# Norms by halves of the tokens, the last unit in pieces, and the final and attention norms in one pass

## The diff under test

The last unit of a stage computes its four output pieces one after the other, and each is signalled on its own; VectorE adds each piece when it is there. Each token half has its own mean, root, reciprocal and diagonal, and TensorE turns the first half while the second is still summed. The mean and epsilon of the first column half are given to the root as its bias. Filler matmuls are 2 (or 10, ahead of the attention norm) and 1 in place of 14 (or 30). VectorE's subtraction for the next weight unit is put between the first two adds, and ScalarE's work after a norm is ordered anew: split first, weight copy and table load later. The final and the attention norm are made in one pass: `tok` takes `h` times the final weight, both are squared, and the attention's root is computed from the two sums; `h` itself is scaled after. The memory is loaded in halves, and its copy `memT` is gone: both layers' splits read PSUM, and the second weight unit is split between them. The sums of lambda and the rotary angles are moved from the end of the first attention into the first feed-forward stage. Below is the diff, cut to its core.

```diff
-            sp.dma_start(tok[:, :, :], mem[0].rearrange("(t p) d -> p t d", p=P)).then_inc(mem_in, 16)
+            for t in range(NT):
+                sp.dma_start(tok[:, t, :], mem[0, P * t:P * t + P, :]).then_inc(mem_in[t], 16)
             load_cols(mem_u[0], MEMPROJ[0][0], MEMPROJ[0][1])
...
-                at = (lambda k, v: v) if name == "fin" else (lambda k, v: norm_at(name, k, v))
-                if name not in ("mix0", "attn", "ffn2"):
+            def scratch(i):
+                return (p_sb, s_sb)[i // 2][:, 2 * (i % 2):2 * (i % 2) + 2, :].rearrange("p a b -> p (a b)")
+            def square(src, i, column, to):
+                return act.activation(to, piece(src, i), ACT.Square, accum_out=ss[:, column:column + 1])
+            def root(name, t, column):
+                act.wait_ge(nrm["sq"], norm_at(name, "sq", 2 * t + 2))
+                act.wait_ge(nrm["sum"], norm_at(name, "sum", t + 1))
+                act.activation(rms[:, t:t + 1], ss[:, column:column + 1], ACT.Sqrt, bias=ss[:, 4 + t:5 + t],
+                               scale=1.0 / D).then_inc(nrm["rms"], 1)
+            def squares(name, src, loaded, added=None):
+                if name not in ("mix0", "ffn2"):
                     preload(ACT.Sqrt)
                 for i in range(2 * NT):
-                    act.wait_ge(ready, 16 if step == 0 else step * (i + 1))
-                    act.activation((p_sb, s_sb)[i // 2][:, 2 * (i % 2):2 * (i % 2) + 2, :]
-                                   .rearrange("p a b -> p (a b)"), piece(src, i),
-                                   ACT.Square, accum_out=ss[:, i:i + 1]).then_inc(n["sq"], 1)
-                act.wait_ge(n["sum"], at("sum", 1))
-                act.activation(rms[:, 0:NT], ss[:, 4:4 + NT], ACT.Sqrt, bias=eps_col[:, 0:1],
-                               scale=1.0 / D).then_inc(n["rms"], 1)
+                    if added is None:
+                        act.wait_ge(loaded[i // 2], 16)
+                    else:
+                        act.wait_ge(added, i + 1)
+                    square(src, i, i, scratch(i)).then_inc(nrm["sq"], 1)
+                    if i % 2 == 1:
+                        root(name, i // 2, i)
...
             act.wait_ge(consts, 6)
-            squares("mem", tok, mem_in, 0)
+            squares("mem", tok, mem_in)
             high(0)
-            high(1)
-            for k in range(KD):
-                if k % 2 == 0:
-                    act.wait_ge(nrm["tr"], norm_at("mem", "tr", k // 2 + 1))
-                act.activation(memT[:, k, :], b2(k // 2)[:, k % 2, :], ACT.Copy).then_inc(nrm["act"], 1)
             act.wait_ge(cols_ok, 1)
-            act.wait_ge(nrm["act"], norm_at("mem", "act", KD))
             for L in range(2):
                 for k in range(KD):
-                    act.activation(memH[L][:, k, :], memT[:, k, :], ACT.Copy, scale=row(ROW[f"mem{L}"] + k))\
+                    b = k // 2
+                    if k % 2 == 0 and L == 0:
+                        act.wait_ge(nrm["tr"], norm_at("mem", "tr", b + 1))
+                    elif k % 2 == 0:
+                        act.wait_ge(mem_sp, 2 * b + 2)
+                    act.activation(memH[L][:, k, :], b2(b)[:, k % 2, :], ACT.Copy, scale=row(ROW[f"mem{L}"] + k))\
                         .then_inc(mem_ok, 1)
-            squares("mix0", h, x_in, 0)
+                if L == 0:
+                    high(1)
+            squares("mix0", h, x_in)
...
-                    squares(name, h, ffn_out[0], 1)
+                    squares(name, h, None, ffn_out[0])
+                    evac_norm(name, ROW[name], 0)
                     high(ffn_u[0] + 3 * FFN_STEPS + 1)
-                    evac_norm(name, ROW[name], 0)
...
-                    if pair_pv(i) is not None:
+                    if pair_pv(i) is not None and i < STEPS:
                         out_high(pair_pv(i))
-                    for u in (finished(i) if i <= STEPS else ()):
+                    elif i == STEPS:
+                        out_high(len(PAIRS) - 1)
+                    for u in finished(i):
                         if u == 9:
                             evac(u)
                         high(unit[u] + 2)
                         if u < 9:
...
+                name = f"ffn{L}"
+                squares(name, h, None, wo_add[L])
+                evac_norm(name, ROW[name])
+                high(wout_u[L][-1] + 2)
+                preload(ACT.Silu)
...
+                silu(f0, 0)
+                hidden_high(1, 0)
                 if L == 0:
                     act.wait_ge(lam_s, 2)
                     act.activation(lamv[:, 2:4], lamv[:, 0:2], ACT.Exp).then_inc(lam_s, 1)
                     act.wait_ge(tab_v, 5)
                     act.activation(cs[:, 0], ang[:, 0], ACT.Sin).then_inc(tab_s, 1)
                     act.activation(cs[:, 1], ang[:, 1], ACT.Sin).then_inc(tab_s, 1)
...
+                    preload(ACT.Silu)
...
-            squares("fin", h, ffn_out[1], 1)
+            preload(ACT.Sqrt)
+            for i in range(2 * NT):
+                act.wait_ge(ffn_out[1], i + 1)
+                square(h, i, i, scratch(i)).then_inc(fin["sq"], 1)
+                act.wait_ge(fin["w"], i + 1)
+                square(tok, i, 8 + i, view(0, 4, 512)[:, i, :]).then_inc(nrm["sq"], 1)
+                if i >= 2:
+                    root("attn", i - 2, 9 + 2 * (i - 2))
+            evac_norm("attn", ROW["attn"])
             high(ffn_u[1] + 3 * FFN_STEPS + 1)
-            squares("attn", h, fin["out"], 1)
-            evac_norm("attn", ROW["attn"])
+            act.activation(rms[:, 2:4], ss[:, 16:18], ACT.Sqrt, bias=eps_col[:, 0:1], scale=1.0 / D)\
+                .then_inc(fin["rms"], 1)
+            act.wait_ge(fin["rstd"], 1)
+            for t in range(NT):
+                act.activation(h[:, t, :], tok[:, t, :], ACT.Copy, scale=rstd[:, 2 + t:3 + t])
...
-            squares("ffn2", h, wo_add[2], 1)
+            squares("ffn2", h, None, wo_add[2])
+            def token_high(t):
+                act.wait_ge(nrm["rstd"], norm_at("ffn2", "rstd", t + 1))
+                act.activation(tokH[t], h[:, t, :], ACT.Copy, scale=rstd[:, t:t + 1]).then_inc(tok_hi, 1)
+            token_high(0)
+            evac_norm("ffn2", ROW["ffn2"])
+            token_high(1)
             preload(ACT.Exp)
-            act.wait_ge(nrm["rstd"], norm_at("ffn2", "rstd", 1))
-            for t in range(NT):
-                act.activation(tokH[t], h[:, t, :], ACT.Copy, scale=rstd[:, t:t + 1]).then_inc(tok_hi, 1)
-            evac_norm("ffn2", ROW["ffn2"])
             act.wait_ge(ro_v, 1)
...
-                n = nrm
-                if name not in ("mem", "mix0"):
-                    keep_busy(30 if name == "attn" else 14, 0)
-                pe.wait_ge(n["diag"], norm_at(name, "diag", 2))
-                for b in range(4):
-                    for j in range(2):
-                        for t in range(NT):
+                for t in range(NT):
+                    if name not in ("mem", "mix0"):
+                        keep_busy(1 if t else 10 if name == "attn" else 2, 4 - first if t else 0)
+                    pe.wait_ge(nrm["diag"], norm_at(name, "diag", t + 1))
+                    for b in range(4):
+                        for j in range(2):
                             k = 2 * b + j
                             mm = pe.matmul(b2(first + b)[:, j, P * t:P * t + P], src[:, t, P * k:P * k + P],
                                            diag(t), start=True, stop=True)
-                    mm.then_inc(n["tr"], 1)
+                        if t == NT - 1:
+                            mm.then_inc(nrm["tr"], 1)
...
+                    for t, half, a_ in ([(t, half, a_) for t in range(NT) for half in range(2) for a_ in range(2)]
+                                        if last else
+                                        [(t, half, a_) for a_ in range(2) for t in range(NT) for half in range(2)]):
                         k = 2 * i + a_
-                        for half in range(2):
-                            mm = passes(bank[4 + 2 * t + half][:, :], x_part(k, slice(P * t, P * t + P)),
-                                        [a[:, a_, 512 * half:512 * half + 512] for a in w],
-                                        k == 0, k == KD - 1)
-                        if k == KD - 1 and t == 0:
-                            mm.then_inc(rows0, 1)
+                        mm = passes(bank[4 + 2 * t + half][:, :], x_part(k, slice(P * t, P * t + P)),
+                                    [a[:, a_, 512 * half:512 * half + 512] for a in w],
+                                    k == 0, k == KD - 1)
+                        if k == KD - 1 and 2 * t + half < 3:
+                            mm.then_inc(rows, 1)
                     mm.then_inc(w_used, 1)
...
             pe.wait_ge(consts, 6)
-            transposes("mem", tok, 0)
             pe.wait_ge(vec_in, 16 * 9)
```

(206 more changed lines are left out.)

62 lines of the change are left out of this document (21 added, 41 removed).

## The computation

```python
def first_block(x, mem, ...):
    h = x
    for i in range(2):
        xn = rms_norm(h, norm_mix[i])
        mn = rms_norm(mem, norm_mem[i])
        mkv = mn @ w_mem_kv[i]
        proj = xn @ (w_in_fox, w_in_moba)[i]
        ...                                     # self attention and attention into the memory
        h = h + heads @ w_out[i]
        hn = rms_norm(h, norm_ffn[i])
        gu = hn @ w_gate_up[i]
        h = h + (jax.nn.silu(gu[..., :D_FF]) * gu[..., D_FF:]) @ w_down[i]
    return rms_norm(h, norm_final)

def second_block(x, positions, ...):
    h = _rms_norm(x, attn_norm_w)
    z = jnp.einsum('btd,dc->btc', h, w_in)
    ...                                         # rotary and differential attention, gates
    x = x + jnp.einsum('btc,cd->btd', merged, w_out)
    h2 = _rms_norm(x, ffn_norm_w)
    return x + _expert_choice_moe(h2, router_w, w_gate, w_up, w_down)
```

## Baseline

| what | before |
|---|---|
| time, median of 3 runs | 1953.06 us (1951.43 to 1953.68) |
| profiled execution, its own time | 1951.2 us |
| its span, first to last instruction | 1949.4 us |
| mean granted TensorE clock | 0.891 of full speed |
| busy share of TensorE, VectorE, ScalarE | 78%, 32%, 27% |
| chain that ended last | TensorE 46%, DMA 43%, VectorE 4%, ScalarE 3% |
| HBM traffic, mean | 277 GB/s; about 427 GB/s in the second half |

### Profiler output for the unedited kernel

One profiled execution on the slowest core, in us unless ns is written; L12 is line 12 of the kernel. 1 busy time (PEld: TensorE's weight loads), 2 busy tenths in 40 slices (PEclk: granted clock), 3 DMA queues, 4 the chain that ended last, 5 costly groups with the idle time before them and its releaser, 6 DMA issues.

```text
span 1949.4 us, 25931 instructions
## 1 busy us (share of the span) xinstructions
PE 1521.6 (78%) x11219; PEld 1032.8 (53%) x11237; DVE 624.6 (32%) x963; ACT 526.5 (27%) x864; POOL 133.8 (7%) x151
## 2 busy tenths in 40 slices
PE   7999999999999997899888656556565655665555
PEld 7888999887999797789564111111111111111111
DVE  4665544665444554445752000000000000000000
ACT  6445343545343556425631000000000000000000
POOL 0251000031000013410200000000000000000000
PEclk9999999999999988999999787887778788787787
DMA  9443555433555443213097999999999999999997
GB/s 270 140 146 121 187 192 178 148 131 128 174 193 177 136 128 112 86 47 130 1 388 316 426 429 427 427 428 427 428 428 427 427 428 427 428 428 428 427 429 324
DMA packets 138528, 542.00 MB, mean 278 GB/s; under 512 B 10061, under 2 KB 103458, under 8 KB 113858
## 3 DMA queue, kind: packets, MB, share of 16 engines
q1 hardware_dynamic: 138386, 540.50, 70.5%
q0 software_dynamic: 48, 0.13, 0.0%
HBM read 539.56 MB, written 1.05 MB: 277 GB/s over the span
## 4 chain that ended last, share of the span: by engine, by line
PE 46%; DMA 43%; DVE 4%; ACT 3%; POOL 2%; issue 1%; SPq 0%; DVEq 0%; ACTq 0%; POOLq 0%
DMA ew<-in_expert_w_up_dram 14%; DMA ew<-in_expert_w_gate_dram 14%; DMA ew<-in_expert_w_down_dram 14%; PE bank L1049 12%; PE bank L1050 11%; PE bank L1051 11%; PE bank L1532 2%; POOL arena L670 1%; PE bank L1555 1%; ACT wH L713 1%; PE bank L1071 1%; PE bank L1133 1%; DVE wL L1576 1%; PE bank L1262 1%; PE bank L1056 1%
## 5 line engine op out<-in xcount | busy, mean ns | idle before, releaser
L1532 PE MATMUL bank<-ew,xeT 128*32 128x512 f32 x2048 | 344.5, 808 | 231.1 <-DMA ew<-in_expert_w_up_dram 123.5
L1576 DVE TENSOR_TENSOR wL<-ring,wH 128x2048 fp32r<-128x2048 f32 x128 | 295.3, 2307 | 285.9 <-ACT wH L713 285.6
L713 ACT ACTIVATE wH<-ring 128x2048 fp32r<-128x2048 f32 x128 | 244.1, 1907 | 310.1 <-PE bank L1051 307.7
L1532 PEld LDWEIGHTS bank<-ew,xeT 128*32 128x32 f32 x2048 | 65.1, 130 | 495.1 <-DMA ew<-in_expert_w_up_dram 207.4
L1049 PE MATMUL bank<-xH,wH 128*128 128x256 f32 x1056 | 303.5, 287 | 4.4 <-DVE wL L1576 4.2
L1050 PE MATMUL bank<-xL,wH 128*128 128x256 f32 x1056 | 300.1, 284 | 0.0
L1051 PE MATMUL bank<-xH,wL 128*128 128x256 f32 x1056 | 300.0, 284 | 0.0
L1555 PE MATMUL bank<-ew,tok 128*32 128x256 f32 x2048 | 164.6, 478 | 111.6 <-DMA ew<-in_expert_w_down_dram 105.4
L1049 PEld LDWEIGHTS bank<-xH,wH 128*128 128x128 f32 x1056 | 203.8, 193 | 10.4 <-issue 8.1
L1050 PEld LDWEIGHTS bank<-xL,wH 128*128 128x128 f32 x1056 | 204.0, 193 | 0.8
L1051 PEld LDWEIGHTS bank<-xH,wL 128*128 128x128 f32 x1056 | 203.8, 193 | 0.0
(11 more groups left out here) (280 smaller groups left out, 1786.8 us busy)
## 6 DMA issues: line engine op xcount, KB each, us to landing
ew<-in_expert_w_gate_dram SPq DMA_DIRECT2D x64, 2048.0 KB, 46.0
ew<-in_expert_w_up_dram SPq DMA_DIRECT2D x64, 2048.0 KB, 46.2
ew<-in_expert_w_down_dram SPq DMA_DIRECT2D x64, 2048.0 KB, 46.6
ring<-in_w_gate_up_dram SPq DMA_DIRECT2D x44, 1024.0 KB, 5.1
ring<-in_w_down_dram SPq DMA_DIRECT2D x22, 1024.0 KB, 4.9
ring<-in_w_in_dram SPq DMA_DIRECT2D x22, 1024.0 KB, 5.2
ring<-in_w_out_dram SPq DMA_DIRECT2D x12, 1024.0 KB, 4.9
ring<-in_w_in_fox_dram SPq DMA_DIRECT2D x10, 1024.0 KB, 8.9
```

Of the source, the lines that this page charges most:

```text
L713: act.activation(wH[:, n % 2, w], ring[:, slot(n), w], ACT.Copy).then_inc(w_hi, 1)
L1532: mm = pe.matmul(bank[half][32 * j:32 * j + 32, :], xeT[:, k, CAP * e:CAP * e + CAP], w_[:, m, 512 * j:512 * j + 512], start=(k == 0), sto ...
L1576: dve.tensor_tensor(wL[:, n % 2, w], ring[:, slot(n), w], wH[:, n % 2, w].bitcast(F32), ALU.subtract).then_inc(w_split, 1)
```

## Timing with the edit

Run time stayed within half a per cent, down by 0.28%.

The changed kernel takes 1948.11 us (median of 10 runs, 1944.12 to 1950.49), the kernel before 1953.33 us in the same series: a ratio of 0.9972, with a 95% interval of 0.9963 to 0.9982. It is faster by 5.2 us, where 11 were forecast. The profiled execution took 1948.7 us, with a span of 1946.9 us and a mean granted clock of 0.885.

What follows compares the result with a forecast made beforehand. TensorE was taken to bound the kernel up to the experts, the weight stream from there. Start -3, ordinary handovers -8, combined norm -3.7 and lambda work +3.7 summed to -11: 1942 us, range 1937 to 1949.

Steps and rivals of the forecast that it cites:

- TensorE sets the pace up to the experts, and what is saved there reaches the end: Whole kernel: TensorE's products bound it before the experts; then the weight stream, waiting for the first expert, passes savings on.
- The start comes 3 us sooner: Start: without the copy of the turned memory, the first product, at 18.64 us, comes some 3 us sooner.
- Four ordinary handovers save 8 us: Four ordinary norms: handover 5.3 for 7.55 us, -9, less about 1 for the weight split between the adds: -8.
- The combined norm takes 8 us, 3.7 less: Combined norm, 667.65 to 679.37: one pass removes a serial chain, 8 us for 11.72, so -3.7.
- The lambda work stalls TensorE by 3.7 us: First feed-forward: lambda sums and angles stand ahead of the fourth unit's split, a stall of +3.7 us.
- The clock falls after each of five handovers: Five handovers: fewer fillers, clock 2.4 to 1.2 GHz, +29 against -11, 1971 us; slower by over 0.2% given 0.06.

## Afterwards

### Why the forecast had the way right and half the size

The change made the kernel 5.2 us faster (1948.11 for 1953.33 us), where 11 were forecast. The main cause of the gain: TensorE turns the first half of the tokens while the second is still summed. With the turning held back until both halves were summed, with as many fillers as before and the rest of the change left in, the kernel took 1953.38 us, 1.0002 of the kernel before, and each of the four ordinary handovers (from a stage's last product to the next stage's first) was 1.37 us longer.

The main cause of the missing half: the combined final and attention norm was to take 8 us and took 10.40. It is 2.35 of the 5.8 us that the forecast had too many, and 1.63 of these are a fall of TensorE's clock that the forecast had put at nothing. What costs the change most, 4.59 us, is the lambda and angle work (small VectorE and ScalarE instructions that the change moved into the first feed-forward), put where the next weight units queue behind it; but 3.7 of that had been counted. With that work moved to a place with room in the same stage the kernel took 1943.84 us, 0.9953 of before, where the change as made has 0.9972.

- **"TensorE sets the pace up to the experts, and what is saved there reaches the end."** Right in kind, but not in full. In the profiles the first product of the router came 5.18 us earlier, the last products on expert weights 4.01 us earlier, and the end 2.5 us, as those last products took 3.41 us for 1.93. Between the router and these products 0.9 to 1.9 us was lost in every profile with short handovers, and nothing where the turning was held back; what takes it is open. That the medians differ by 5.2 us, as the router's product does, is then no proof of this step.
- **"The start comes 3 us sooner."** Mis-sized: 2.07 us in the profile, and 1.03 to 2.35 us in the profiles of six variants that leave the start alone. The transpose of the norm weights now stands first in TensorE's order and waits for a DMA until 10.70 us, though the memory's first diagonal is ready at 6.50 us. That wait was not counted; no run takes it away, so its share is not shown.
- **"Four ordinary handovers save 8 us."** They saved 7.47 us (1.88, 1.56, 1.87 and 2.16). The forecast took the longest, ahead of the router, for all four; they end at 5.42 to 5.45 us, where 5.3 was estimated. Half-turning is 1.37 us of each, measured by taking it away, of which some 0.2 may be the fillers of that run.
- **"The combined norm takes 8 us, 3.7 less."** This step failed most: 10.40 us, 1.35 less. TensorE ran out of fillers, idled 2.35 us, and its granted clock was 0.54 for the next 3.7 us, so the first half's transposes took 3.67 us for 1.95. With 21 fillers in place of 10 the clock stayed at 1.00 and the handover took 8.77 us. Even so the first diagonal came 4.5 us after the last product, behind the passes of VectorE and ScalarE, and the estimate stayed 0.8 us too low. The Trainium skill, "TensorE: Matmul & The Clock Gate", section "HAM oscillation — how this bites in real kernels", tells of an idle wait after which the next work starts at half clock; the trace agrees in kind, with 0.54 granted behind the gap.
- **"The lambda work stalls TensorE by 3.7 us."** The kind was right, the size 4.59, and it came near by two errors that partly cancel: the idle time is 2.86 us and not 3.7, and 1.7 us more, for which the forecast had no term, is lost at a granted clock of 0.68 behind it. The reason given, one split behind 3.5 us of VectorE work, was only half of it: with that split put ahead, a stall of 2.81 us came back at the next unit, through ScalarE's tables and its late weight copy, and the stage stayed at 193.82 us.
- **"The clock falls after each of five handovers" (the way to slower, given little).** It did not fall at the four ordinary ones, where TensorE idles some 0.7 us; it fell at the combined norm and behind the lambda stall. The argument against it, that 1.67 us of idle time had not done it before, said nothing on gaps of 2.4 and 2.9 us. So the sum had no term for the clock, and it cost 1.6 us at the one place and 1.7 at the other.
- **Not forecast at all:** the second block up to its last product took 1.08 us longer in the profile. In the six variants that stretch was 326.5 to 328.9 us, in the kernel before 327.05; the edits do not explain the spread, and it is left open.

By terms, forecast and measured up to the router: start -3 and -2.07, handovers -8 and -7.47, combined norm -3.7 and -1.35, lambda work +3.7 and +4.59, second block 0 and +1.08, others 0 and +0.04. Every one missed on the same side, and half of 11 us was gone.

### What to carry to other kernels

Splitting a norm by halves pays through TensorE, which takes its work in the program's order: what it can do for the first half (here 16 transposes, 1.95 us) no longer stands behind the second half's sums. Before moving small work into a "free" stage, look on every engine it uses at what queues behind it, above all the next weights' preparation; the same work a little later can be free (here ScalarE's table loads, 17 us later in the stage). When a shorter chain lets fillers be cut, count the idle time left up to the next real matmul, since a fall of the clock is paid on the path behind it.

### What the runs showed of the hardware

In the first feed-forward an idle gap of 2.86 us was followed by a granted clock of 0.68 over the next 5.3 us in the profile of the changed kernel, and one of 2.85 us by a clock of 1.00 in the profile of the kernel with 21 fillers ahead of the combined norm, whose work is the same up to there. The stage took 193.82 us in one and 192.32 us in the other: the same gap may or may not bring the clock down from 2.4 to 1.2 GHz, so one profile is not enough to price it.

In the kernel with the lambda work moved to where there is room, each load of one of ScalarE's function tables took 1.28 us, and the function behind the first began 1.30 us after the load did (200.45 to 201.75). The Trainium skill, "ScalarE: Activation LUTs", section "What ACT_TABLE_LOAD costs", has about 1283 ns for the load, and the trace agrees; it adds a drain of about 1380 ns at every switch, which these rows do not show, and the rows decide.
